# Weight slots overwritten by their remainders: seven slots refilled after TensorE, and two homes for the norm vectors

**Trace summary.** The page is one execution under the profiler, slowest core; times in us unless marked ns, Lnnn a source line. Parts: engine busy times, 40 slices in busy tenths (PEclk is TensorE's granted clock), DMA queues, the critical chain, the costliest instruction groups (busy, mean ns, idle before and its releaser), DMA issues.

```text
span 1808.6 us, 23003 instructions
## 1 busy us (share of the span) xinstructions
PE 1729.3 (96%) x8610; PEld 1468.6 (81%) x8610; DVE 1250.4 (69%) x1177; ACT 912.0 (50%) x788; POOL 268.1 (15%) x411
## 2 busy tenths in 40 slices
PE   7999998999899999889999999999999999999994
PEld 6888778999788887778888888888888888888883
DVE  1183745445404646559888889889898888898895
ACT  2220003533212210247777777777777777776772
POOL 6810521384220026100000000000000000000000
PEclk9999999999899989979999999999999999999997
DMA  9532138655355202549999999899999899998991
GB/s 247 160 113 70 53 117 217 203 187 181 99 147 163 93 30 81 195 172 371 366 333 365 352 348 376 322 371 368 325 369 377 319 373 346 348 376 323 371 375 41
DMA packets 229329, 454.07 MB, mean 251 GB/s; under 512 B 7904, under 2 KB 78560, under 8 KB 229264
## 3 DMA queue, kind: packets, MB, share of 16 engines
q1 hardware_dynamic: 227120, 448.33, 70.2%
q0 software_dynamic: 2144, 4.86, 1.7%
HBM read 452.10 MB, written 1.05 MB: 251 GB/s over the span
## 4 chain that ended last, share of the span: by engine, by line
PE 89%; DVE 5%; issue 2%; POOL 2%; ACT 1%; DMA 1%; DVEq 0%; SPq 0%; ACTq 0%; POOLq 0%
PE bank L947 82%; PE bank L1302 2%; PE bank L1366 1%; DMA raw<-in_w_in_dram 1%; PE bank L1130 1%; PE bank L992 1%; ACT split L772 1%; PE bank L1140 1%; DVE y_l L1760 1%; PE bank L1385 0%; POOL stat L631 0%; DVE h_att L1554 0%; DVE h_t L1448 0%; DVE stat L1438 0%; DVE work L1509 0%
## 5 line engine op out<-in xcount | busy, mean ns | idle before, releaser
L1434 DVE TENSOR_TENSOR split<-raw,split 128x2048 fp32r<-128x2048 f32 x336 | 768.0, 2290 | 112.3 <-ACT split L772 108.7
L772 ACT ACTIVATE split<-raw 128x2048 fp32r<-128x2048 f32 x336 | 643.5, 1918 | 224.5 <-PE bank L947 224.5
L947 PE MATMUL bank<-split,xe_h 128*128 128x512 f32 x1792 | 576.3, 393 | 1.1 <-DVE xe_l L1725 1.1
L947 PEld LDWEIGHTS bank<-split,xe_h 128*128 128x128 f32 x1792 | 337.7, 188 | 72.0 <-issue 1.4
L947 PE MATMUL bank<-split,xe_l 128*128 128x512 f32 x896 | 349.8, 390 | 0.0
L947 PE MATMUL bank<-split,et_h 128*128 128x512 f32 x896 | 286.9, 391 | 2.1 <-DVE et_l L1746 2.1
L947 PE MATMUL bank<-hT,raw 128*128 128x256 f32 x960 | 217.3, 387 | 0.0
L947 PEld LDWEIGHTS bank<-hT,raw 128*128 128x128 f32 x960 | 184.7, 194 | 29.5 <-issue 3.8
L630 POOL TENSOR_SCALAR stat<-stat 128x1 f32<-128x1 f32 (+1 forms) x10 | 1.9, 193 | 1390.4 <-DVE stat L1442 1157.1
L947 PEld LDWEIGHTS bank<-split,et_h 128*128 128x128 f32 x896 | 168.9, 189 | 37.4 <-DVE et_l L1746 2.3
L947 PEld LDWEIGHTS bank<-split,xe_l 128*128 128x128 f32 x896 | 169.1, 189 | 33.5
(11 more groups left out here) (330 smaller groups left out, 1743.1 us busy)
## 6 DMA issues: line engine op xcount, KB each, us to landing
raw<-in_moe_w_gate_dram SPq DMA_DIRECT2D x112, 1024.0 KB, 6.3
raw<-in_moe_w_up_dram SPq DMA_DIRECT2D x112, 1024.0 KB, 6.0
raw<-in_moe_w_down_dram SPq DMA_DIRECT2D x112, 1024.0 KB, 5.5
raw<-in_w_in_dram SPq DMA_DIRECT2D x36, 1024.0 KB, 5.2
raw<-in_ffn_w_gate_dram SPq DMA_DIRECT2D x11, 1024.0 KB, 5.5
raw<-in_ffn_w_up_dram SPq DMA_DIRECT2D x11, 1024.0 KB, 5.3
raw<-in_ffn_w_down_dram SPq DMA_DIRECT2D x11, 1024.0 KB, 5.0
raw<-in_w_o_dram SPq DMA_DIRECT2D x8, 1024.0 KB, 5.2
```

The costliest lines, as they stand in the source:

```text
L772: act.activation(whi[(N_SPLIT + j) % SPLIT], raw[s], ACT.Copy).then_inc(S("hi_full"), 1)
L947: ins = pe.matmul(dst, lhs, rhs, start=start, stop=stop)
L1434: dve.tensor_tensor(wlo[m], raw[s], whi[m].bitcast(F32), ALU.subtract).then_inc(S("lo_full"), 1)
```

**Old kernel.**

- time, median of 3 (lowest, highest): 1802.44 us (1801.52, 1803.65)
- the profiled execution: its time, its span: 1810.3 us, 1808.6 us
- TensorE (PE) busy, whole span: 1729.3 us, 96%
- VectorE (DVE), ScalarE (ACT), GpSimd (POOL) busy: 1250.4, 912.0, 268.1 us
- HBM read, mean rate: 452.1 MB, 251 GB/s
- chain that ended last: PE 89%, of it 82% the matmuls of L947

**Reference program.**

```python
for l in range(2):
    proj = h @ w_in[l]                            # 1024 x 4804
    ...                                           # S5, HGRN2 and sparse attention: y_ssm, y_hg, y_att
    mixed = g[:, :, 0] * y_ssm + g[:, :, 1] * y_hg + g[:, :, 2] * y_att
    h = layer_norm(ALPHA * h + mixed @ w_o[l], ln_g[l, 0], ln_b[l, 0])
    if l == 0:
        ffn = swiglu(h, w_gate, w_up, w_down)     # width 2816
    else:
        for e in range(8):                        # top 2 of 8 experts, width 3584
            gate_e = jnp.sum(jnp.where(top_idx == e, top_w, 0.0), axis=-1)
            ffn += gate_e[:, None] * swiglu(h, wg[e], wu[e], wd[e])
    h = layer_norm(ALPHA * h + ffn, ln_g[l, 1], ln_b[l, 1])
```

**Change tried.** There are seven raw slots in place of six, and each has a second name `low`, a float32r tile at the same address: the subtraction writes the remainder over the raw chunk that it reads. The three remainder buffers are gone. SyncE refills the slot of a split chunk when `split_free` says that TensorE has gone past it, no longer at `lo_full`. The norm vectors of the mixer's norms lie in `lng_mix`, in memory that the mixer has used until the logits "lg" are made, and those of the feed-forward norms in `lng_ffn`; the former are loaded after "lg" 5 and after `rotations(0)`.

```diff
-RAW, SPLIT = 6, 3
+RAW, SPLIT = 7, 3
...
+        raw_at = arena[0]
         raw = [sb(f"raw{i}", [P, SLOT]) for i in range(RAW)]
+        low = [place(f"low{i}", [P, SLOT], F32R, raw_at + 4 * SLOT * i) for i in range(RAW)]
...
-        lng = sb("lng", [P, 2, D])
...
+        lng_mix = place("lng_mix", [P, 2, D], F32, arena[0])
         cT = sb("cT", [P, 4, T])
+        kT = sb("kT", [P, 4, T])
         qiT = sb("qiT", [P, 2, T])
-        kT = sb("kT", [P, 4, T])
...
-        split_mem = [sb(f"split{i}", [P, SLOT], F32R) for i in range(2 * SPLIT)]
-        whi = [split_mem[i] for i in (0, 1, 2)]
-        wlo = [split_mem[i] for i in (4, 3, 5)]
+        whi = [sb(f"high{i}", [P, SLOT], F32R) for i in range(SPLIT)]
...
+        lng_ffn = sb("lng_ffn", [P, 2, D])
+        lng = [lng_mix, lng_ffn]
...
             if name in split_at:
-                eng.wait_ge(S("lo_full"), split_at[name] + 1)
+                eng.wait_ge(S("split_free"), split_at[name] + 1)
                 return
...
-                    sp.wait_ge(S("lo_full"), it * N_MOE + (N_SPLIT + j + ahead * N_MOE - RAW + 1))
+                    sp.wait_ge(S("split_free"), it * N_MOE + (N_SPLIT + j + ahead * N_MOE - RAW + 1))
...
                 l, j = divmod(n, 2)
-                if n > 0:
+                if j == 0:
+                    full(pool, "lg", l, 5)
+                else:
                     pool.wait_ge(S("h_ready"), 2 * n)
-                pool.dma_start(lng[:, 0, :], ln_g[l, j:j + 1, :].to_broadcast((P, D))).then_inc(S("norm_in"), 16)
-                pool.dma_start(lng[:, 1, :], ln_b[l, j:j + 1, :].to_broadcast((P, D))).then_inc(S("norm_in"), 16)
+                pool.dma_start(lng[j][:, 0, :], ln_g[l, j:j + 1, :].to_broadcast((P, D))).then_inc(S("norm_in"), 16)
+                pool.dma_start(lng[j][:, 1, :], ln_b[l, j:j + 1, :].to_broadcast((P, D))).then_inc(S("norm_in"), 16)
...
-                load_norm(2 * l)
...
                 if l == 0:
                     rotations(0)
 
+                load_norm(2 * l)
                 pool.wait_ge(S("ho_sum"), L)
...
                 dve.wait_ge(S("hi_full"), x.it * N_MOE + (N_SPLIT + j + 1))
-                dve.tensor_tensor(wlo[m], raw[s], whi[m].bitcast(F32), ALU.subtract).then_inc(S("lo_full"), 1)
+                dve.tensor_tensor(low[s], raw[s], whi[m].bitcast(F32), ALU.subtract).then_inc(S("lo_full"), 1)
```

More of the change, by code:

```diff
@@ L315, in hybrid_kernel @@
         over_i = sb("over_i", [1, 1], I32)
+        lng_ffn = sb("lng_ffn", [P, 2, D])
+        lng = [lng_mix, lng_ffn]
         moe_end = arena[0]
+        assert ffn_end + 4 * STILES * P <= moe_end - 8 * D
         tab_tmp = [place("tab_tmp0", [P, STILES, P], F32, tmp_at), place("tab_tmp1", [P, STILES, P], F32, ffn_end)]
@@ L1216, in split_chunk @@
                         pe.wait_ge(S("lo_full"), m + 1)
-                        return whi[m % SPLIT], wlo[m % SPLIT]
+                        return whi[m % SPLIT], low[job_at[name] % RAW]
                     def up(kind, c):
@@ L1290, in halves @@
                 pe.wait_ge(S("lo_full"), x.it * N_MOE + (N_SPLIT + j + 1))
-                m = (N_SPLIT + j) % SPLIT
-                return whi[m], wlo[m]
+                return whi[(N_SPLIT + j) % SPLIT], low[moe_slot(j)[0]]
             def gather(x, sel_made):
@@ L1425, in lo @@
                 dve.wait_ge(S("hi_full"), m + 1)
-                dve.tensor_tensor(wlo[m % SPLIT], raw[n % RAW], whi[m % SPLIT].bitcast(F32), ALU.subtract
+                dve.tensor_tensor(low[n % RAW], raw[n % RAW], whi[m % SPLIT].bitcast(F32), ALU.subtract
                                   ).then_inc(S("lo_full"), 1)
@@ L1444, in layer_norm @@
                 dve.wait_ge(S("norm_var"), TB * n + tb + 1)
-                link(dve.scalar_tensor_tensor(h_t[:, tb, :], h_t[:, tb, :], mv[:, tb, 0:1], lng[:, 0, :],
+                link(dve.scalar_tensor_tensor(h_t[:, tb, :], h_t[:, tb, :], mv[:, tb, 0:1], lng[n % 2][:, 0, :],
                                               ALU.subtract, ALU.mult))
                 dve.wait_ge(S("norm_rstd"), TB * n + tb + 1)
-                dve.scalar_tensor_tensor(h_t[:, tb, :], h_t[:, tb, :], rstd[:, tb:tb + 1], lng[:, 1, :],
+                dve.scalar_tensor_tensor(h_t[:, tb, :], h_t[:, tb, :], rstd[:, tb:tb + 1], lng[n % 2][:, 1, :],
                                          ALU.mult, ALU.add).then_inc(S("h_ready"), 1)
```

**Effect.** Run time went up by 0.58%.

| | before | after |
|---|---|---|
| time, median (lowest, highest) | 1802.47 us (1801.20, 1809.79), 6 runs | 1818.23 us (1811.58, 1821.95), 6 runs |
| ratio after to before, 95% interval | | 1.0058 (1.0035 to 1.0080) |
| profiled execution, span | 1808.6 us | 1820.2 us |
| PE, PEld busy | 1729.3, 1468.6 us | 1739.1, 1460.8 us |

The change makes the kernel slower by 0.6%: by the ratio about 10.5 us (1802.4 x 0.0058), by the medians 15.8 us.

What follows compares the result with a forecast made beforehand. The prediction took TensorE to bound the expert loop, with the DMA engines nearly full (0.96). From 1802.4 us it added 1 us for the loop and took off 0.5, about 1803 us, range 1798 to 1813.

Steps and rivals of the forecast that it cites:

- TensorE is the bound at the full clock: Loop over the experts: TensorE busy 906.9 of 910 us, 1.1 us of matmul waits, so better weight buffering cannot win.
- the sum: Whole kernel: 1802.4 + 1 - 0.5, about 1803 us.
- The remainder written in place: VectorE's subtraction over the raw chunk: claimed to be the same 2,290 ns operation as before.
- The reserve of the ring: Expert loop: refill within six chunks, 15.0 us, against 12.9 us needed; 2.1 us left, 1 us lost in the whole loop.
- A seventh prefetch and later norm vectors: Start of the kernel, before the expert loop: worth 0 to 1 us.
- The likeliest case: Whole kernel: time within 0.2% of before, chance 0.58.
- The way to slower that was named: Experts: reserve gone by each expert's end, landings beyond 10 us, 1.5 us lost in each of eight, giving 1815 us.

**Why the prediction was wrong about TensorE and right about the ring.**

**The main cause of the measured loss.** Writing the remainder over the raw chunk moved what TensorE streams from byte offset 1856 to 128 modulo 2048 in each partition, while the high parts stayed at 1856. In the experts this stretches the distance from one matmul of 512 columns to the next from 227.3 to 232.0 ns. For the 504 such matmuls of an expert that is 2.4 us; about 2.0 us remain, because the longer gaps behind the transposes and ahead of the scatters shrink. The profiled executions show 2.3 us from the first matmul of the experts to the first scatter and 14.0 us from there to the last scatter, 16.3 us in all. Moving the old remainder buffers by 64 bytes in the kernel before, with nothing else of the change, gave the same 232.0 ns and a ratio of 1.0078; giving the slots of the changed kernel the common offset gave 227.2 ns and 0.9985.

**Why the whole kernel lost less than 16 us.** The profiled execution grew by 11.6 us (1808.6 to 1820.2) and the ratio puts the loss at 10.5 us. The dense part gave back 1.3 us, and the stretch from its last matmul of `xh` and `xl` to the first matmul of the experts, the second mixer, 2.9 us (319.0 to 316.1). That stretch took 318.9 or 319.0 us in all four profiled kernels with high parts and remainders at 1856, and 313.4 to 316.1 us in all four with either of them moved off it, with a granted clock between 650 and 680 us of 0.75 to 0.88 in the former and 1.00 in the latter. The window for the kernel before, then after (PEclk is the third field from the end):

```profile
650.00:680.00 30.00, 30.00 (x120) 24.79 (x120) 16.25 (x24) 2.88 (x5) 9.74 (x8) 0.75 0.03 9
```

```profile
650.00:680.00 30.00, 28.12 (x150) 23.07 (x150) 20.59 (x26) 3.47 (x6) 14.01 (x11) 1.00 0.20 71
```

Why the granted clock is higher there with the moved tiles was not tested.

**"TensorE is the bound at the full clock, and nothing that buffers weights better can win there."** Right, and the step that failed is what was built on it: the sum took TensorE's rate as fixed and gave the expert loop +1 us, where the runs show +16.3 us. The rate was taken from a busy time of 906.9 of 910 us and a clock of 1.00. Both stayed (907.8 us, 1.00) while 64 fewer matmuls fitted into the stretch. A saturated engine was read as one whose speed the diff could not touch, and every possible loss was looked for in waits. Of these it also read one too few: besides 1.1 us there were 3.1 us ahead of the scatters, which fell to 2.2 us.

**"The remainder written in place is the same 2,290 ns operation."** Right for VectorE (median 2,292 before, 2,293 ns after) and incomplete: the same line changes from which address TensorE reads the remainder.

**The reserve of the ring: 15.0 us for a turn against 12.9 us needed, nearly no loss.** Right in its outcome, with the reserve sized too small: 2.5 us for a chunk came from counting 48 matmuls in 10 us as if all had 512 columns, but shorter ones of the transposes were among them. Twelve matmuls at 227.3 ns are 2.7 us, so six chunks are 16.4 us and the reserve was 3.5 us, not 2.1. TensorE's matmuls waited for no weights in the experts after the change, and the late refill alone in the kernel before, with only six slots, gave 1.0003 (0.9987 to 1.0020). The way to slower that was named, landings beyond 10 us, did not come; the slowest landing went from 8.7 to 6.5 us. That it did so because transfers now start one by one at TensorE's pace fits this, but is not shown. The forecast thus had slower with 0.31 and a path to 1815 us, but by a mechanism that took no part.

**A seventh prefetch and later norm vectors, 0 to 1 us.** Not contradicted. With remainders in separate buffers and everything else of the change in place the ratio was 0.9988 (0.9972 to 1.0003), a gain too small to be told from none. The dense part gained 1.3 us in the profiled executions (177.4 to 176.0 us from the first to the last matmul of `xh` and `xl`), and since moving the remainders by 320 bytes alone in the kernel before gave the same rate there (117.9 against 120.0 ns), this too is the offset.

**The time.** 1803 us was predicted; the ratio puts it at 1812.9 us, 0.1 us inside the range of 1798 to 1813, and the median of its own runs, 1818.2 us, outside. That it lies inside is luck: the sum lacked the 16.3 us, and a gain in the second mixer that it did not have either took part of them back. The likeliest case, a time within 0.2%, was wrong.

What stays open is why the offset acts. Two simple rules were tried against it: that the two streamed tiles need only agree, and that only agreement with the activations counts. With high parts and remainders both at 128, the distance was 229.1 ns, which fits neither. Nor was it tried to move the activations along, or to shift a tile by less than 64 bytes or by 128. What is shown is the effect of the places 0 and 64 modulo 128.

**What to carry to other kernels.**

When a change renames or overlays buffers, compare the byte offsets of what TensorE reads before and after, modulo 128 at least, as carefully as the waits; here a shift of 64 bytes cost 0.8% and a seventh slot gained nothing that could be measured. On a TensorE-bound stretch judge by matmuls started per microsecond, or by the distance of their starts, since busy time did not show the slower rate here (906.9 and 907.8 of 910 us). If a memory-saving overlay turns out slower without a new wait, move the base before giving up the overlay: with the small tiles ahead of the slots it cost nothing.

**What the runs showed of the hardware.**

- The rate of back-to-back float32r matmuls depends on where their operands begin in a partition: 227.3, 232.0 or 229.1 ns for 512 columns and 120.0, 117.9 or 114.3 ns for 256, all at the full granted clock and with no wait in the trace. The layouts that were slower with 512 columns, where the parts are streamed, were faster with 256, where the parts are loaded as weights. The Trainium skill says in SBUF — State Buffer, section Operand start alignment, that an SBUF operand must start at a multiple of its element size, 4 bytes for fp32. The runs agree: tiles moved by 64 and by 320 bytes, both multiples of 4, were read as before. The 64-byte shift cost 4.7 ns a matmul.
- With the remainders at 128 or 1920 modulo 2048 and all else at 1856, the starts follow a repeating pattern of 15 matmuls (about 225 to 240 ns, 232.0 on average) that does not change with chunk, slot or expert. With all at 1856 the first ten matmuls behind each group of transposes are uneven too (230, 233, 236, 224, 231, ... ns) before they settle at 227, 227, 226.
- Refilling later did not lengthen transfers: with the refill moved to TensorE's release and nothing else changed, the slowest landing was 6.6 us against 8.7 us, at 355 against 350 GB/s.
